# Reordering key and compression blocks in the weight stream of a hybrid attention layer, and projecting the indexer's keys transposed

### Which function is being tuned?

```python
h = RMSNorm(x)
# one combined projection, cut into columns:
nq, nkc, nvc, nks, nvs, nkw, nvw, ng, nz, dq, dk, dv, iq, ik, iw, dz, mg_nsa, mg_dsa = split(h @ w_in)
kc = rms(compress(nkc)); vc = compress(nvc)          # c1, c2: silu(blocks of 32 tokens @ w1) @ w2
o_nsa = gates * [attention to compressed, selected (ks) and window (kw) keys] * silu(nz)
score = sum_heads(relu(iq . ik) * iw)                # lightning indexer, 16 heads of 64
o_dsa = attention(rms(dq), rms(dk), dv over the top-64 keys by score) * silu(dz)
y = sigmoid(mg_nsa) * (o_nsa @ w_up_nsa) + sigmoid(mg_dsa) * (o_dsa @ w_up_dsa)
x = x + y @ w_out
x = x + (p @ w_ple_proj) * sigmoid(rms(x) @ w_ple_gate)
```

### What does the change do?

The stream's order becomes `ks, c1, dk, c2, dq, kw, dz, mg1` in place of `ks, c1, c2, dq, dk, dz, kw, mg1`, and all engines follow it. The turn of `ks` moves into `dk`, that of `dk` into `dq`, that of `kw` from `mg1` into `dz`. The indexer's keys, so far projected as tokens x 64, scaled by each token's rstd, doubled and transposed, are now projected as 64 x tokens with the weights stationary, in both halves of the partitions; VectorE scales them by a row of rstd that TensorE spreads over the partitions from two diagonal matrices.

```diff
-BLOCKS = [..., ("ks", 4), ("c1", 4), ("c2", 4),
-          ("dq", 8), ("dk", 4), ("dz", 8), ("kw", 4), ("mg1", 8), ...
+BLOCKS = [..., ("ks", 4), ("c1", 4), ("dk", 4),
+          ("c2", 4), ("dq", 8), ("kw", 4), ("dz", 8), ("mg1", 8), ...
 # ScalarE
-            for t in range(TT):
-                for d in range(2):
-                    s.activation(ik2[:, t, d, :], acc[b][:, t * ID:(t + 1) * ID], ACT.Copy, scale=rstd[:, t:t + 1]).then_inc(small_step, 1)
...
-            turned(BS0, S0_IK, ikT[:, :], aux[BS0][:, 0:T])
+            turned(BS0, S0_IK, key_rstd[:, :], aux[BS0][:, 0:T])
...
             keys_out(SLC, "ks")
-            for kv in range(2):
-                block_out(("c1", "c2")[kv], [(hid4[:, kv, :], 0, HID, None)], 0, 1.0)
+            block_out("c1", [(hid4[:, 0, :], 0, HID, None)], 0, 1.0)
+            high_parts("dk", (0, 1))
             keys_turned(SLC, T_KS)
+            high_parts("dk", (2, 3))
+            keys_out(DSA, "dk")
+            block_out("c2", [(hid4[:, 1, :], 0, HID, None)], 0, 1.0)
+            keys_turned(DSA, T_DK)
...
-            high_parts("dk", (0, 1))
+            high_parts("kw", (0, 1))
             block_out("dq", [(q_nat[1][:, :, :], 0, N, HG)])
-            high_parts("dk", (2, 3))
+            high_parts("kw", (2, 3))
...
-            keys_out(DSA, "dk")
-            keys_turned(DSA, T_DK)
-            high_parts("kw", (0, 1))
-            gate_path(1, "dz")
-            high_parts("kw", (2, 3))
             keys_out(WIN, "kw")
             keys_turned(WIN, T_KW)
+            gate_path(1, "dz")
 # VectorE
+            for t in range(TT):
+                v.tensor_scalar(ssx_junk[:, t * P:(t + 1) * P], ident[:, :], rstd[:, t:t + 1], None, ALU.mult).then_inc(diag_ready, 1)
...
+            v.tensor_tensor(ikT[:, :], acc[b][:, 0:T], key_rstd[:, :], ALU.mult).then_inc(acc_out[b], 1)
...
             low_parts("ks", range(KEY_CHUNKS))
             k_normed(SLC, "ks")
+            low_parts("dk", range(KEY_CHUNKS))
+            k_normed(DSA, "dk")
...
-            low_parts("dk", (0, 1))
+            low_parts("kw", (0, 1))
             q_normed(1, "dq")
-            low_parts("dk", (2, 3))
-            k_normed(DSA, "dk")
-            low_parts("kw", (0, 1))
-            z_gated(1, "dz")
             low_parts("kw", (2, 3))
             k_normed(WIN, "kw")
+            z_gated(1, "dz")
 # TensorE
-            for t in range(TT):
-                for kt in range(KD):
-                    if t == 0:
-                        pe.wait_ge(h_ready, kt + 1)
-                    mm.matmul(o[:, t * ID:(t + 1) * ID], hT[:, kt, t * P:(t + 1) * P], w[:, kt * SMALL:kt * SMALL + ID],
+            for kt in range(KD):
+                pe.wait_ge(h_ready, kt + 1)
+                for half in range(2):
+                    mm.matmul(o[half * OWN:(half + 1) * OWN, 0:T], w[:, kt * SMALL:kt * SMALL + ID], hT[:, kt, :],
                               start=(kt == 0), stop=(kt == KD - 1))
...
             every("ks")
             compress(0, "c1")
-            compress(1, "c2")
...
+            every("dk", lambda i: keys_turned("ks", T_KS) if i == 0 else None)
+            compress(1, "c2")
...
-                    keys_turned("ks", T_KS)
+                    keys_turned("dk", T_DK)
...
-            every("dk", during_dk)
-            own("dz", h_own, KD, lambda i: keys_turned("dk", T_DK) if i == 4 else None)
-            every("kw")
+            every("kw", during_kw)
+            own("dz", h_own, KD, lambda i: keys_turned("kw", T_KW) if i == 4 else None)
...
-                if m == MG_FIRST - 1:
-                    keys_turned("kw", T_KW)
```

More of the change, by code:

```diff
@@ L62 @@
 PITCH = 2 * CHUNK + 384
-BLOCKS = [("small", 1), ("iq", 8), ("nq", 8), ("nz", 8), ("kc", 4), ("mg0", 8), ("ks", 4), ("c1", 4), ("c2", 4),
-          ("dq", 8), ("dk", 4), ("dz", 8), ("kw", 4), ("mg1", 8), ("mg2", 8), ("mg3", 8),
+BLOCKS = [("small", 1), ("iq", 8), ("nq", 8), ("nz", 8), ("kc", 4), ("mg0", 8), ("ks", 4), ("c1", 4), ("dk", 4),
+          ("c2", 4), ("dq", 8), ("kw", 4), ("dz", 8), ("mg1", 8), ("mg2", 8), ("mg3", 8),
           ("un0", 4), ("ud0", 4), ("un1", 4), ("ud1", 4), ("out0", 8), ("out1", 8), ("ple", 1), ("ga", 8), ("gb", 5)]
@@ L102 @@
 BT, BS0, BS1, BO = 0, 1, 2, 3
-T_SS, T_IQ, T_NQ, T_KC, T_KS, T_DQ, T_DK, T_KW, T_ATT, T_Y, T_X = 1, 2, 3, 4, 5, 6, 7, 8, 9, 17, 19
+T_SS, T_IQ, T_NQ, T_KC, T_KS, T_DK, T_DQ, T_KW, T_ATT, T_Y, T_X = 1, 2, 3, 4, 5, 6, 7, 8, 9, 17, 19
 S0_IK, S0_IDX, S0_ATT = 1, 2, 4
@@ L153, in build @@
         k_gain = sb("k_gain", [P, 4])
-        ik2 = sb("ik2", [P, TT, 2, ID])
+        key_rstd = sb("key_rstd", [P, T])
         small_own = sb("small_own", [P, SMALL_OWN])
@@ L255, in build @@
             sem(n) for n in ("x_step", "x_picked", "sq_ready", "sq_summed", "ssx_step", "rstd_ready", "h_ready", "own_ready"))
-        mask_step, gain_ready, small_step, ng_ready, gates_step = (
-            sem(n) for n in ("mask_step", "gain_ready", "small_step", "ng_ready", "gates_step"))
+        mask_step, gain_ready, small_ready, diag_ready, ng_ready, gates_step = (
+            sem(n) for n in ("mask_step", "gain_ready", "small_ready", "diag_ready", "ng_ready", "gates_step"))
         iq_ready, scored, masked, topk_step, dsa_step = (
@@ L374, in _ @@
             k_root(SLC, "ks")
+            k_root(DSA, "dk")
             pool.wait_ge(kc_sq, 1)
@@ L380, in _ @@
             q_root(1)
-            k_root(DSA, "dk")
             k_root(WIN, "kw")
@@ L465, in _ @@
             b = bank_of("small")
-            for t in range(TT):
-                for d in range(2):
-                    s.activation(ik2[:, t, d, :], acc[b][:, t * ID:(t + 1) * ID], ACT.Copy, scale=rstd[:, t:t + 1]).then_inc(small_step, 1)
-            s.activation(small_own[:, :], acc[b][:, TT * ID:TT * ID + SMALL_OWN], ACT.Copy,
-                         scale=rstd[:, TT:TT + 1]).then_inc(acc_out[b], 1)
-            act.wait_ge(acc_out[b], 1)
+            s.activation(small_own[:, :], acc[b][:, T:T + SMALL_OWN], ACT.Copy, scale=rstd[:, TT:TT + 1]).then_inc(small_ready, 1)
+            act.wait_ge(small_ready, 1)
             s.activation(ng_t[:, :], small_own[:, 0:NGH], ACT.Tanh, scale=0.5).then_inc(ng_ready, 1)
@@ L647, in _ @@
             v.tensor_tensor(k_gain[:, 3:4], vec[:, V_DQ:V_DQ + 1], vec[:, V_DK:V_DK + 1], ALU.mult).then_inc(gain_ready, 1)
+            dve.wait_ge(rstd_ready, 2)
+            dve.wait_ge(drained[BT], T_SS)
+            for t in range(TT):
+                v.tensor_scalar(ssx_junk[:, t * P:(t + 1) * P], ident[:, :], rstd[:, t:t + 1], None, ALU.mult).then_inc(diag_ready, 1)
             dve.wait_ge(ng_ready, 1)
@@ L662, in _ @@
                                 ALU.subtract).then_inc(h_split, 1)
+            b = bank_of("small")
+            dve.wait_ge(small_ready, 1)
+            dve.wait_ge(drained[BS0], S0_IK)
+            v.tensor_tensor(ikT[:, :], acc[b][:, 0:T], key_rstd[:, :], ALU.mult).then_inc(acc_out[b], 1)
             for r in range(2):
@@ L682, in q_normed @@
                 if m:
-                    dve.wait_ge(k_ss, 1)
+                    dve.wait_ge(k_ss, 2)
                 j3 = junk[:, :].rearrange("p (j d) -> p j d", j=HG)
@@ L697, in k_normed @@
                 j3 = junk[:, :].rearrange("p (j d) -> p j d", j=4)
-                dve.wait_ge(q_ss, 2 if turn else 1)
+                dve.wait_ge(q_ss, 2 if turn == 2 else 1)
                 if turn:
@@ L947, in _ @@
                     at = kt * SMALL + ID + half * SMALL_OWN
-                    e = mm.matmul(o[half * OWN:(half + 1) * OWN, TT * ID:TT * ID + SMALL_OWN], h_own[:, kt, :],
+                    e = mm.matmul(o[half * OWN:(half + 1) * OWN, T:T + SMALL_OWN], h_own[:, kt, :],
                                   w[:, at:at + SMALL_OWN], start=(kt == 0), stop=(kt == KD - 1))
@@ L962, in index_round @@
                 pe.wait_ge(drained[BT], T_IQ)
-                pe.wait_ge(drained[BS0], S0_IK)
+                pe.wait_ge(acc_out[bank_of("small")], 1)
                 for e in range(2):
@@ L974, in during_nq @@
                 if i == 2:
-                    pe.wait_ge(small_step, 2 * TT)
-                    turn(BS0, S0_IK, [ik2[:, t, :, :].rearrange("p a d -> p (a d)") for t in range(TT)])
+                    pe.wait_ge(diag_ready, TT)
+                    bank_free(BS0, S0_IK)
+                    mm.matmul(aux[BS0][:, 0:T], ones[:, :], ssx_junk[:, :], start=True, stop=True).then_inc(filled[BS0], 1)
                     pe.wait_ge(acc_out[bank_of("iq")], 1)
@@ L1041, in _, with during_kw @@
             own("dq", h_own, KD, during_dq)
-            def during_dk(i):
+            def during_kw(i):
                 if i == 1:
```

### Where does the old version spend its time?

How to read it: one execution, slowest core, us unless ns; L and a number is a source line. 1 busy time by engine, 2 the same in 40 slices (tenths; PEclk the granted TensorE clock), 3 DMA queues, 4 the chain that set the end, 5 groups by cost and what they waited for, 6 DMA issues and landing times.

```text
span 444.1 us, 4620 instructions; the slowest of 8 cores (441.4 to 444.1 us)
## 1 busy us (share of the span) xinstructions
PE 379.9 (86%) x1965; PEld 193.1 (43%) x1965; DVE 111.5 (25%) x231; ACT 87.5 (20%) x151; POOL 20.7 (5%) x49
## 2 busy tenths in 40 slices
PE   0599998659999998689999999999999777776775
PEld 0594332127835873137835863444343212222223
DVE  2924204724204310025214313221310101010101
ACT  2803111014132311124215313123310000000000
POOL 3001001000023001001010001000000000000010
PEclk9999898999898899989899899999998989899999
DMA  7999999999999999999999999999999999999995
GB/s 209 334 342 325 334 342 340 336 336 344 336 334 348 323 331 332 344 342 338 349 341 350 344 341 348 344 345 342 342 338 344 347 339 347 342 344 339 324 333 176
DMA packets 12581, 147.55 MB, mean 332 GB/s; under 512 B 1552, under 2 KB 1936, under 8 KB 3856
## 3 DMA queue, kind: packets, MB, share of 16 engines
q1 hardware_dynamic: 12048, 146.84, 97.4%
q10 hardware_dynamic: 512, 0.42, 0.4%
HBM read 146.99 MB, written 0.26 MB: 332 GB/s over the span
## 4 chain that ended last, share of the span: by engine, by line
PE 51%; DMA 35%; DVE 6%; issue 4%; ACT 3%; POOL 0%; DVEq 0%; ACTq 0%
DMA ring<-in_w_stream 28%; PE acc L886 23%; PE acc L905 7%; PE acc L907 6%; PE acc L906 6%; DMA ring<-in_w_gate 6%; PE acc L941 2%; DMA vec<-in_vec 2%; PE aux_s L1058 2%; PE acc L921 2%; ACT prob L542 1%; DVE x_own L603 1%; DVE w_lo L721 1%; ACT w_hi L426 1%; PE aux_t L956 1%
## 5 line engine op out<-in xcount | busy, mean ns | idle before, releaser
L886 PE MATMUL acc<-ring,h_own 128*64 128x512 f32 x576 | 141.2, 633 | 13.5 <-DMA ring<-in_w_stream 13.5
L886 PEld LDWEIGHTS acc<-ring,h_own 128*64 128x64 f32 x576 | 39.4, 143 | 92.6 <-issue 73.4
L905 PE MATMUL acc<-w_hi,hT_hi 128*128 128x512 f32 x128 | 53.4, 417 | 4.8 <-DVE w_lo L721 4.8
L721 DVE TENSOR_TENSOR w_lo<-ring,w_hi 128x2048 fp32r<-128x2048 f32 x16 | 36.9, 2306 | 73.7 <-ACT w_hi L426 73.7
L907 PE MATMUL acc<-w_lo,hT_hi 128*128 128x512 f32 x128 | 52.7, 412 | 0.0
L906 PE MATMUL acc<-w_hi,hT_lo 128*128 128x512 f32 x128 | 52.7, 412 | 0.0
L426 ACT ACTIVATE w_hi<-ring 128x2048 fp32r<-128x2048 f32 x16 | 30.7, 1916 | 54.4 <-PE acc L907 29.5
L886 PE MATMUL acc<-ring,yT 128*64 128x512 f32 x128 | 30.9, 624 | 12.1 <-DMA ring<-in_w_stream 12.1
L886 PE MATMUL acc<-ring,oT 128*64 128x512 f32 x128 | 32.4, 659 | 5.8 <-DMA ring<-in_w_stream 5.8
L905 PEld LDWEIGHTS acc<-w_hi,hT_hi 128*128 128x128 f32 x128 | 25.9, 202 | 14.4 <-issue 7.7
L907 PEld LDWEIGHTS acc<-w_lo,hT_hi 128*128 128x128 f32 x128 | 25.9, 202 | 5.4
(11 more groups left out here) (192 smaller groups left out, 245.9 us busy)
## 6 DMA issues: line engine op xcount, KB each, us to landing
ring<-in_w_stream SPq DMA_DIRECT2D x63, 2048.0 KB, 23.9
ring<-in_w_gate SPq DMA_DIRECT2D x8, 768.0 KB, 29.2
hT<-in_x_t SPq DMA_DIRECT2D x2, 1024.0 KB, 9.3
ring<-in_w_stream SPq DMA_DIRECT2D x2, 1024.0 KB, 24.2
ring<-in_w_gate SPq DMA_DIRECT2D x3, 512.0 KB, 25.1
ring<-in_w_ple SPq DMA_DIRECT2D x1, 1024.0 KB, 32.4
ring<-in_w_small SPq DMA_DIRECT2D x1, 832.0 KB, 14.2
ring<-in_w_gate SPq DMA_DIRECT2D x2, 256.0 KB, 21.8
```

Source lines behind the costliest of these rows:

```text
L721: v.tensor_tensor(w_lo[:, slot, :], ring[:, slot, :], w_hi[:, i % HI, :].bitcast(F32), ALU.subtract).then_inc(w_split, 1)
L886: e = mm.matmul(o[half * OWN:(half + 1) * OWN, 0:width], src[:, kt, :], w[:, (2 * k + half) * width:(2 * k + half + 1) * width], start=(kt ...
L905: mm.matmul(o[t][:, :], high, w_hi[:, i % HI, cols], start=(kt == 0), stop=False)
```

### What were the times without the change?

| | |
|---|---|
| time, median of 3 | 447.27 us |
| the profiled execution's own time | 445.9 us |
| its span on the slowest core (core 4) | 444.1 us |
| spans of the cores | 441.4 to 444.1 us |
| granted TensorE clock, median of die 0 and of die 1 | 0.901, 0.938 |
| TensorE, VectorE, ScalarE, GpSimd busy | 379.9, 111.5, 87.5, 20.7 us |
| weight queue, share of 16 DMA engines | 97.4% |
| chain that ended last: TensorE, DMA | 51%, 35% |
| `w_hi` of one chunk on ScalarE (mean) | 1916 ns |
| `w_lo` of one chunk on VectorE (mean) | 2306 ns |

### What happened to the run time?

New time over old: 1.0241, so slower.

The changed kernel takes 456.63 us (median of 6 runs) beside 447.05 us of the kernel before in the same runs (also 6): 9.6 us or 2.14% between the medians, slower. The ratio of the fast runs is 1.0241, 95% interval 1.0212 to 1.0271, and lies above that of the medians because one of them took 462.18 us, with the four cores of die 1 at a granted clock of 0.83 to 0.84. The profiled execution took 456.46 us, its slowest core (core 7) 454.6 us. The prediction had 447.6 us and a range up to 450.0.

A forecast was written before the change was run, and what follows sets the result against it. The prediction took the weight stream, at about 340 GB/s, to bound the kernel where the change acts. Its terms summed to 0 us on the path, with some loss possible: 447.6 us, range 446.2 to 450.0.

The forecast's parts named there:

- Bound by the stream; TensorE counts only if the queue runs dry: Where the change acts: weight stream binds at about 340 GB/s; TensorE's speed counts only if the 12-chunk ring fills and queue empties.
- The new projection is off the path: At TensorE's start: the small projection loses two passes and four scaled copies, saving some microseconds, none on the path.
- dk behind c1 is the one place that gets tighter, TensorE starts it at 172.0 us: At dk: first rounding follows c1's copy out (167.40 us), then 0.38 + 1.9 and 2.3 us; dk starts about 172.0 us.
- The queue's reserve falls to about 3 us, but not below zero: At the load of chunks 60 and 61: released 197.4 us, pair before lands 200.4; reserve falls from about 11 us.
- its rival: At the load queue: over 3 us from release to first bytes, or a late die, gives 449.5 us; slower: 0.36.
- The terms of dk: In dk: 5.9 us per key chunk, four with the turn of ks 24.4 us, so dk ends at 196.4 us.
- The strongest way to the other side: Slow first bytes (over 3 us) or lower-clock die 1-2 us later: queue dry once or twice, 449.5 us; slower: 0.36.

### Why was the prediction wrong?

The main cause of the loss: in the new order ScalarE rounds dk's first chunk only after c1's copy out, so TensorE waits 4.7 us and then starts dk at half its clock. It frees the slots that the next loads need, those of dk's first and third chunk, after the load queue has run empty. The DMA engines, which set the time, stand idle for 10.7 us of the slowest core (share 0.61 and 0.44 from 180 to 200 us). With the rounding of dk put ahead of those copies and nothing else changed, the cost of the change falls from 6.1 us (451.49 beside 445.34 us) to 1.4 us (446.10 beside 444.66 us) on a second chip; with the old projection, from 6.1 us (450.75) to 1.3 us (445.97).

- "Bound by the stream; TensorE counts only if the queue runs dry": right. The time lost is the DMA's idle time, 10.7 us for 9.6 us measured, and 1.3 for 1.4 us with dk's first rounding put ahead.
- "The new projection is off the path": right. Alone it measured 444.56 beside 444.66 us. What it does to the clock is said below.
- "dk behind c1 is the one place that gets tighter, TensorE starts it at 172.0 us": right in place and, on the second chip, in time. With the new order alone, core 0 there started dk at 172.13 us, behind a copy of c1 at 167.48. But on the chip of the forecast the changed kernel started dk at 175.7 to 178.5 us. The forecast had kept c1's copy out at the 167.40 us of before; it came at 171.0 to 173.8, after a stretch at a granted clock of 0.80.
- "The queue's reserve falls to about 3 us, but not below zero": this is the step that failed. The forecast set the end of c2's first chunk (197.4 us) against the landing of the pair loaded before (200.4 us). It took that landing for the moment at which the queue empties, had no term for the time from a release to the next bytes (only its rival named one), and left out the load that waits for dk's third chunk. The landings were read rightly: in the trace of the kernel before, core 4, chunk 57 lands at 194.41 us and chunk 59 at 200.41. But a landing is the last of 16 increments of the load's semaphore, and the first came at 190.61 and at 196.96 us. With the new order alone, core 0, the 16 for chunk 57 came from 187.91 to 192.14 us, and the DMA share fell over that stretch, as the next load was not yet issued:

```profile
187.00:188.00 1.00, 1.00 (x6) 0.82 (x5) 0.49 (x1) 0.47 (x1) 0.00 (x0) 0.81 0.99 328
188.00:189.00 1.00, 1.00 (x6) 0.82 (x5) 1.00 (x1) 0.00 (x0) 0.00 (x0) 0.81 0.59 246
190.00:191.00 1.00, 1.00 (x5) 0.85 (x4) 0.00 (x0) 0.00 (x0) 0.00 (x0) 0.81 0.19 82
192.00:193.00 1.00, 1.00 (x6) 0.82 (x5) 0.00 (x0) 0.00 (x0) 0.00 (x0) 0.82 0.00 0
194.00:195.00 1.00, 1.00 (x6) 0.79 (x6) 0.00 (x0) 0.00 (x0) 0.00 (x0) 1.00 0.85 262
```

  (Columns: stretch and its length, busy us and instructions of TensorE, its weight loads, VectorE, ScalarE, GpSimd, granted clock, DMA share, GB/s.) The first packets of the next load started at 194.06 us, 2.5 us after dk's third chunk was used at about 191.6; in the changed kernel the two restarts took 2.5 us (from 186.1) and 2.2 us (from 197.6). By the forecast's own terms dk's third chunk was used at 172.0 + 3 x 5.9 + 0.7 = 190.4 us, so bytes would flow again at about 192.7. In the trace before, that is inside the stretch in which the 16 increments for chunk 57 come on core 4 (190.6 to 194.4) and behind it on core 0 (188.1 to 192.1): no reserve was left, even with TensorE on time. A count of bytes could have shown it. Up to chunk 57 the weight queue moves 2 x 1024 + 832 + 57 x 1024 KB = 62.7 MB. Core 4 had moved 189 us x 329 GB/s = 62.2 MB before the change,

```profile
0.00:189.00 189.00, 156.53 (x818) 88.01 (x820) 61.01 (x116) 46.13 (x65) 15.03 (x36) 0.95 0.99 329
```

  of them 0.5 MB in other queues; the remaining 1.1 MB take some 3 us, which gives 192 us (an estimate), in the middle of its 16 increments.
- The terms of dk were short as well: 5.9 us for each chunk. In the changed kernel its first chunk takes 8.3 us after the wait, 5.7 us of it with matmuls 0.43 us apart at a granted clock of 0.50, the lower of the two levels of 1.2 and 2.4 GHz; with the new order alone it takes 7.0 us. The trace before shows the same on core 0, whose dk starts behind a wait of 2.42 us with matmuls 0.43 us apart.
- The strongest way to the other side, a queue that runs dry once or twice, is what happened. Of its two conditions the first, over 3 us from a release to the first bytes, did not hold (2.2 to 2.5 us); the second, TensorE late by a microsecond or two, held and more (3.7 to 6.5 us at dk). Its price, 449.5 us, was too low by 7 us.

What adds the rest on the first chip (9.6 against 6.1 us) stays open. There the granted clock was 0.80 from 40 to 170 us in the changed kernel (0.86 and 0.90 on cores 0 and 7 before), c1 was done at 173.1 us on the slowest core, and all later marks move with it. On the second chip the clock stood at 0.90 to 0.97 on the eight cores with the new projection alone. Whether chip or projection lowered it wasn't separated.

Stretches of 10 us at 0.81 stand on both dies in the trace of every one of these runs. The Trainium skill (TensorE: Matmul & The Clock Gate, "Seeing it yourself") states a limiter at 13/16 of the clock, 81.2%, once three cores of a die run dense matmuls, which holds while that load lasts. The rows agree in the level. They don't agree in the holding: the changed kernel on the first chip stands at 1.00 on all eight cores from 210 to 330 us, with TensorE busy 114 to 116 of the 120 us.

The Trainium skill (DMA: Bandwidth & Descriptors, "Why a DMA increments its semaphore by 16 and not by 1") says that a transfer runs on up to 16 engines that finish independently, and that its semaphore is full only when the last is done. The trace agrees: on core 4 before, the 16 increments for chunk 57 came between 190.61 and 194.41 us.

### What carries over to other kernels?

In a kernel that a load ring binds, moving blocks is safe only as far as the ring's reserve goes, and the reserve is read at every load: the moment its slot is freed plus the time until bytes flow, against the moment at which the queue begins to run empty. That moment isn't the landing of the load before: it came up to 3.8 us ahead of it here. Read it from the DMA share, or count it from GB/s and bytes. When a block moves, move the preparation of its first operand on the other engines with it, ahead of copies that wait for the block now in front of it: that one ordering was 4.8 of the 6.1 us that the new order cost by itself.

### What was not expected of the hardware?

A wait of 4.7 us on TensorE cost 2.4 us more than itself: the next chunk of 24 matmuls took 8.3 in place of 5.9 us, the first 13 of them 0.43 us from start to start at a granted clock of 0.50. And behind that stretch, in the changed kernel on the first chip, the granted clock stood at 1.00 on all eight cores from 210 to 330 us, where the kernel before had 0.89 to 0.93. That brought no time, since the stream bounds that stretch. The wait isn't needed for it: on the second chip, with the new projection alone in the old order, where TensorE waited 2.4 us ahead of dk, the four cores of die 1 had 0.99 to 1.00 in the same stretch. What sets it stays open.
